# Pooling products of a tile issued between the second and third v group of the next tile

## The diff under test

The four pooling products of tile j-1 and the four ScalarE instructions that scale them become functions of their own. They are called, for j > 0, after v group 1 of tile j on TensorE and after the gelu of v group 1 on ScalarE; those of the last tile are called in the MLP, behind the first pass's eight groups of tile 0 (TensorE) and their relus (ScalarE). VectorE and GpSimd are left as they are.

```diff
--- before.py
+++ after.py
@@ pe_prog, even(l, j): behind each v group @@
                 ins.then_inc(*GRP.inc((l, "V", j, gi)))
+                if j > 0 and gi == 1:
+                    pool_products(l, j - 1)
@@ pe_prog, even(l, j): its end @@
                 ins.then_inc(*GRP.inc((l, "chunk", j, gi)))
+
+        def pool_products(l, j):
+            n = span(j, OUT0[l])[1]
             for g in range(4):
                 b = newbank((l, "poolw", j, g), AEV, (l, "yb", j, g))
                 w.wait_ge(DMX, (l, "pooled", j, g))
                 pe.matmul(PS(b, n), lhsT=POOLW(l, g), rhs=MX(4 + g, n), start=True, stop=True).then_inc(*GRP.inc((l, "poolw", j, g)))
@@ pe_prog, ffn(l) @@
                     if p == 0 and j == 0:
+                        if l % 2 == 0:
+                            pool_products(l, NT - 1)
                         norm(l, "ffn", 2)
                         if l % 2 == 0:
                             wout_even(l, NT - 1, range(KC))
@@ act_prog, even(l, j): behind each gelu @@
+                if j > 0 and gi == 1:
+                    pool_rows(l, j - 1)
@@ act_prog, even(l, j): its end @@
+
+        def pool_rows(l, j):
+            n = span(j, OUT0[l])[1]
             for g in range(4):
                 w.wait_ge(GRP, (l, "poolw", j, g))
                 w.wait_ge(TAB, "ptab")
                 act.activation(out=MX(4 + g, n), in_=PS(bank[(l, "poolw", j, g)], n), func=AF.Copy,
-                               scale=pt(C_BSC + i * 4 + g)).then_inc(*AEV.inc((l, "yb", j, g)))
+                               scale=pt(C_BSC + l // 2 * 4 + g)).then_inc(*AEV.inc((l, "yb", j, g)))
@@ act_prog, ffn(l) @@
+                    if l % 2 == 0 and p == 0 and j == 0:
+                        pool_rows(l, NT - 1)
```

## What the kernel has to compute

```python
def even_mixer(h, pos0, hist_pool, w_in, w_out, a_w_s, a_b_s, a_ln_g, a_ln_b, b_pool_w, b_scale):
    n, t, _ = h.shape
    z = h @ w_in
    a = jax.nn.gelu(z[..., :2 * A_WIDTH])
    u = a[..., :A_WIDTH]
    v = layer_norm(a[..., A_WIDTH:], a_ln_g, a_ln_b)
    ya = chunk_gating(u.reshape(n, t, A_HEADS, A_HEAD_DIM), v.reshape(n, t, A_HEADS, A_HEAD_DIM),
                      a_w_s, a_b_s).reshape(n, t, A_WIDTH)
    xb_ext = jnp.concatenate([hist_pool.astype(z.dtype), z[..., 2 * A_WIDTH:]], axis=1)
    pooled = multiscale_pool(xb_ext, pos0).astype(h.dtype).reshape(n, t, B_GROUPS, B_GROUP_DIM)
    yb = jnp.einsum("ntgc,gcd->ntgd", pooled, b_pool_w).reshape(n, t, B_WIDTH) * b_scale
    y = jnp.concatenate([ya, yb], axis=-1) @ w_out
    return y, v, xb_ext[:, -POOL_HIST:]
```

## Baseline

| what | value |
|---|---|
| median of 3 runs | 3321.37 us (3316.59 to 3358.48) |
| the profiled execution | 3321.04 us, span of its slowest core 3319.5 us |
| TensorE matmuls busy | 3021.5 us, 91% |
| VectorE busy | 1613.2 us, 49% |
| ScalarE busy | 957.4 us, 29% |
| GpSimd busy | 626.2 us, 19% |
| granted TensorE clock of the cores, mean | 0.963 to 0.967 |

### One profiled run, no edit

One profiled execution on the slowest core, in us unless ns is written; L12 is line 12 of the kernel. 1 busy time (PEld: TensorE's weight loads), 2 busy tenths in 40 slices (PEclk: granted clock), 3 DMA queues, 4 the chain that ended last, 5 costly groups with the idle time before them and its releaser, 6 DMA issues.

```text
span 3319.5 us, 46383 instructions; the slowest of 8 cores (3300.0 to 3319.5 us)
## 1 busy us (share of the span) xinstructions
PE 3021.5 (91%) x15834; PEld 1444.3 (44%) x15834; DVE 1613.2 (49%) x2752; ACT 957.4 (29%) x1626; POOL 626.2 (19%) x555
## 2 busy tenths in 40 slices
PE   2688999999777999999997999999978799999996
PEld 1233444444333444444443444554533345455453
DVE  2666533335344574343457654333534458434345
ACT  1443311113353242111234431111334324212123
POOL 2362200003321040000142340000133203100013
PEclk8799999999998999999998999999989899999998
DMA  8103131230523031130330051131152403023012
GB/s 186 36 1 52 26 51 22 30 52 1 99 92 73 13 52 24 29 51 1 51 57 12 1 77 27 25 52 26 26 89 78 97 14 52 9 44 52 8 32 102
DMA packets 115250, 151.14 MB, mean 46 GB/s; under 512 B 21328, under 2 KB 79568, under 8 KB 114768
## 3 DMA queue, kind: packets, MB, share of 16 engines
q0 software_dynamic: 76864, 96.85, 19.0%
q1 hardware_dynamic: 38160, 51.32, 5.2%
HBM read 227.20 MB, written 17.02 MB: 74 GB/s over the span
## 4 chain that ended last, share of the span: by engine, by line
PE 80%; DMA 7%; DVE 5%; POOL 3%; issue 2%; ACT 2%; another core or an unknown queue 1%; SPq 0%; DVEq 0%; POOLq 0%; ACTq 0%
PE ps L613 31%; PE ps L597 31%; PE ps L450 9%; PE ps L529 4%; DMA ws<-cscr 3%; PE ps L518 3%; POOL acc L1393 2%; PE ps L540 2%; DMA cscr<-ws 1%; PE ps L461 1%; DVE h_sb L938 1%; DMA ring<-btab 1%; POOL ws L1440 1%; DVE ws L1030 1%
## 5 line engine op out<-in xcount | busy, mean ns | idle before, releaser
L597 PE MATMUL ps<-h_sb,ring 128*128 128x512 bf16 (+4 forms) x5120 | 1048.2, 366 | 4.4 <-DMA ring<-w_ff 3.3
L613 PE MATMUL ps<-ws,ring 128*128 128x512 bf16 (+4 forms) x5120 | 1043.0, 364 | 0.0
L946 DVE TENSOR_TENSOR x_sb<-ps,x_sb 128x512 f32<-128x512 f32 (+4 forms) x880 | 521.3, 647 | 811.4 <-PE ps L613 687.6
L876 ACT ACTIVATE ws<-ps 128x512 f32<-128x512 f32 (+4 forms) x640 | 362.1, 568 | 1394.1 <-PE ps L597 1284.9
L597 PEld LDWEIGHTS ps<-h_sb,ring 128*128 128x128 bf16 x5120 | 502.6, 98 | 536.5 <-issue 8.9
L613 PEld LDWEIGHTS ps<-ws,ring 128*128 128x128 bf16 x5120 | 500.9, 98 | 529.7
L1304 DVE TENSOR_TENSOR ws<-ws 128x512 bf16<-128x512 f32 (+4 forms) x640 | 409.2, 653 | 450.6 <-ACT ws L876 449.6
L450 PE MATMUL ps<-h_sb,ring 128*128 128x512 bf16 (+6 forms) x2240 | 475.4, 372 | 65.9 <-ACT ws L725 43.5
L450 PEld LDWEIGHTS ps<-h_sb,ring 128*128 128x128 bf16 x2240 | 221.1, 100 | 311.5 <-issue 90.0
L1373 POOL DMA_DIRECT2D ring<-w_ff x64 | 52.7, 825 | 1435.8 <-PE ps L597 1186.6
L1393 POOL TENSOR_TENSOR acc<-acc,sqb 128x512 f32<-128x512 f32 (+6 forms) x240 | 290.1, 1209 | 93.4 <-ACT sqb L653 67.3
(11 more groups left out here) (113 smaller groups left out, 1142.2 us busy)
## 6 DMA issues: line engine op xcount, KB each, us to landing
ring<-w_ff POOLq DMA_DIRECT2D x64, 1024.0 KB, 9.1
ws<-cscr SPq DMA_DIRECT2D x40, 543.0 KB, 4.8
ring<-w_in_odd POOLq DMA_DIRECT2D x10, 1024.0 KB, 13.4
x_sb<-xin SPq DMA_DIRECT2D x4, 2048.0 KB, 20.0
yT<-ws SPq DMA_DIRECT2D x32, 256.0 KB, 2.1
ring<-w_in_even POOLq DMA_DIRECT2D x6, 1024.0 KB, 12.2
cscr<-ws SPq DMA_DIRECT2D x40, 136.0 KB
ring<-w_out_even POOLq DMA_DIRECT2D x4, 1024.0 KB, 28.6
```

Source lines behind the costliest of these rows:

```text
L597: ins = pe.matmul(PS(b, n), lhsT=RA(s, k, c % 4), rhs=hs(k, c0, n), start=(k == 0), stop=(k == KC - 1))
L613: ins = pe.matmul(PS(bs[o - o0], n), lhsT=RB(s, k % 4, o), rhs=ACTB(k, n), start=(k == 0), stop=(k == KC - 1))
L876: act.activation(out=RT(q, n), in_=PS(bank[(l, "1", p, j, c)], n), func=AF.Relu).then_inc(*AEV.inc((l, "relu", p, j, c)))
L946: dve.tensor_tensor(out=xs(o, c0, n), in0=PS(bank[(l, *name, "mm", j, o)], n), in1=xs(o, c0, n), op=ALU.add).then_inc(*XUP.inc((l, *name, ...
```

## Expected

TensorE was taken to bound the kernel, in step with VectorE and ScalarE around the change. 3321 + 14 (boundaries) + 2 (layer 0) - 3 (layer 2) = 3334 us, taken as 3331 for absorbed lateness; range 3316 to 3344.

## On the chip

The edit cost 0.88% of the run time.

The kernel with the change took 3347.53 us (median of 5 runs) against 3321.37 us before; the ratio is 1.0088, 95% interval 1.0056 to 1.012, about 29 us slower. The medians count every execution, the ratio only those in which no die ran at a lowered clock. The predicted direction held; the predicted 3331 us (+10) and the range up to 3344 us did not.

The account below looks back on a forecast made before the run.

Parts of the forecast that it names:

- The predicted direction: Whole kernel: slower, 3331 us against 3321, with 0.97 on staying within 2%.
- The mechanism: Tile boundaries: last product needs group 1's gelu, behind the third gated row; first scaled row frees v group 2's bank, about 215.1.
- The products' old waits: TensorE's waits for VectorE's pooled rows: 17.6 us over the run, all the change can win at its old place.
- the failed step: Tile boundaries: v groups end near 219.0 against 217.22, 1.8 us later; eight boundaries give +14 us.
- the one boundary that it read: Layer 0 near 209 us: TensorE stood 3.52 us before the last pooling product, then started the next tile's v groups.
- The row read for the four v groups: Layer 0's boundary near 209 us: the four v groups took 7.87 us and ended at 217.22.
- the two v groups behind the stall: Tile boundaries, after the first scaled row: two groups of 1.97 us, a quarter of 7.87 each, end near 219.0.
- lateness that later waits would absorb: Whole kernel: part of the lateness vanishes in later waits, so 3331 us was taken instead of the sum 3334.
- The last tile: Products behind the MLP's first eight groups: layer 0 +2 us with late weights, layer 2 -3 us from hidden waiting.
- the late release of the slab with the pooling weights: EC slab freed some 10 us later, successor needed only after 64 output products of 13.98 us: counted as nothing.
- The forecast for the other side: V groups' lateness absorbed by the later chain, 17.6 us of waits mostly won: about 3308 us; no separate chance given.

## Looking back

### Why the direction held and the size did not

**Main cause.** The kernel took 1.0088 of the time before, about 29 us more, most of it from a new wait. At each of the eight tile boundaries of the even layers, the products now sit between v groups, and v group 2 can't start until ScalarE has scaled the first row. ScalarE does that only behind the gelu of v group 1, which waits for VectorE's third gated row. With the change made at the boundaries alone the kernel took 1.0085 of the time before (interval 1.0065 to 1.0105), and TensorE's stretches there grew by 23.1 us, against 23.3 with the whole change. With the third and fourth product on other banks the wait moved to v group 2 (26.7 us in 8 waits on core 5) and the time stayed at 1.0093. With ScalarE's rows ahead of the gelus, and the products on the two banks that these rows free, 17.4 of the 23.3 us came back and the time fell to 1.0049.

**The mechanism was forecast.** The prediction named this chain: bank rotation, gelu of group 1, third gated row, first scaled row. It also had its length: it put v group 2 at 215.1 us, 11.7 behind the start of the gating products (203.44), and measured are 11.8 in the mean. Place by place that agreement is partly luck: the eight boundaries lie between 8.2 and 16.8, the one that it read at 9.3. The products' old waits did vanish, and the v groups start 21.4 us earlier in sum over the eight boundaries (mean over the cores: 4.0 us after the gating products before, 1.3 after).

**Its size was the failed step.** The prediction took 1.8 us per boundary, 14 us in all. Measured are 23.3 us, 2.9 per boundary. Over all cores, the output groups started 12.5 us behind the gating products before and 17.0 after, 4.4 us later; of this 1.6 us was made up before Z. The prediction had 13.8 and 15.6 at the one boundary that it read. There were two faults.

- That boundary, layer 0's third on core 5, the slowest core, was late already before: TensorE had just stood 3.52 us for a pooled row, a wait that the change could set against the new one. The other seven cores stood 0 to 0.6 us there. Only the fourth boundary of each layer had 3.5 us on every core, and the mean over all boundaries and cores was 1.7. This is 1.3 of the 2.6 us that are missing from 1.8 to 4.4. (The row read for the four v groups, 7.87 us, covers 30 of their 32 matmuls; all 32 took 8.30 us and ended at 217.65. The slip is 0.4 us and hardly moves the estimate.)
- It put the two v groups behind the stall at 1.97 us each, 3.9 together. Behind the stall the granted clock is lower (mean 0.68 over them, 1.00 before), and they took 5.3 us in the mean, 1.4 more; this is the other half. The first two took 4.2 us in place of 4.7, as no wait for a pooled row stands before them any more. All four took 9.5 us a boundary in place of 8.1, so 1.3 of the 4.4 us is the clock.

The prediction also took 3 us off its sum for lateness that later waits would absorb; what was made up is already in the 2.9.

**The last tile.** In layer 0 the prediction had +2 us, since the MLP's weights land late anyhow; measured +1.5, in line. In layer 2 it had -3 us, as no wait for weights was seen there; measured +4.1. TensorE came to the MLP 5.3 us earlier and then waited for its second slab, on core 5 for 7.38 us:

```profile
1938.80 1.08 PE L502 MATMUL ps<-ring,ws 128*64 128x128 bf16 x32
1939.42 1.67 POOL L1387 DMA_DIRECT2D ring<-w_ff  x2
1940.46 4.17 PE L602 MATMUL ps<-h_sb,ring 128*128 128x288 bf16 x32 [0.58 <-ACT ws L746]
1952.02 5.82 PE L602 MATMUL ps<-h_sb,ring 128*128 128x288 bf16 x32 [7.38 <-DMA ring<-w_ff]
1957.68 1.03 PE L511 MATMUL ps<-mix,ring 128*128 128x512 bf16 x4
```

Before, on the same core:

```profile
1922.44 1.67 POOL L1373 DMA_DIRECT2D ring<-w_ff  x2
1928.84 9.61 PE L597 MATMUL ps<-h_sb,ring 128*128 128x288 bf16 x64 [1.12 <-ACT mix L744]
```

The slab was asked for at 1939.42 and landed at 1951.8, and TensorE went on at 1952.02. Before, it stood for the pooled row ahead of the MLP and then passed from the first four groups to the next without such a wait. There was little to give away: by the trace the slab landed at 1933.4, 11.0 us after it was asked for, and the second four began at 1934.5. In both kernels GpSimd asks for it right behind its window sums, 0.6 us after the gating products start, so an earlier TensorE only waits longer for the same landing. A half that took 4.17 us took 5.82 behind the wait, and the four products and the wait for their rows now stand behind it. With the last tile alone moved, the kernel took 1.0021 of the time before. That the late release of the slab with the pooling weights would cost nothing was right: its user (L620) waits 0.0 us.

**Not foreseen.** Four banks taken inside the MLP shift its rotation of eight, so that the odd layer's first projection takes a bank that VectorE has yet to add to x: 1.8 us in each of two layers. The prediction had nothing for it. Moving the rotation on by four removed it.

**The sum.** 23.3 + 5.6 + 3.5 is 32.5 us with unrounded terms. The mean span of a core grew by 28.6 us in the profiled runs (3309.1 to 3337.7); the other 3.9 us lie in the remaining stretches, 2.3 of them ahead of the first gating products, where the two kernels do the same. The timed ratio gives 29.

**The forecast for the other side** (lateness absorbed, waits won) fell: 21.4 us of earlier v groups were turned into longer waits behind them. The same move without the coupling still came to 1.0049, and the last tile alone to 1.0021, so in that form too the boundaries gained nothing; 5.9 us in layer 0 are explained only in part.

### What to carry to other kernels

Work moved between two others brings its buffer rotation and its consumer's queue along: write down, for each buffer that it takes, which instruction frees it, and what stands ahead of that one in its engine's queue. Size a wait over every place and core where the code runs, not at the one where the profile shows the largest, since the others have no slack to set against it. And look at whoever shares the rotation later: four takes in the MLP's first pass cost 1.8 us some 520 us later, at the entry of the next layer.

### What the runs showed of the hardware

A wait that keeps TensorE mostly idle costs more than its length: behind the stalls two v groups took 5.07 to 5.30 us at the boundaries shown, against 3.61 with ScalarE's rows ahead of the gelus, where the waits before them were 0.20 to 0.82 us. Over all boundaries and cores they took 3.6 us before and 5.3 with the change, at mean granted clocks of 1.00 and 0.68.

GpSimd and VectorE slowed each other at the longest product wait of layer 0, on the slowest core of the change. VectorE's four window additions took 3.98 us while GpSimd summed squares, and 3.11 at the same step of the other cores:

```profile
209.10 3.98 DVE L1044 TENSOR_TENSOR ws<-ws 128x526 f32<-128x526 f32 x4
210.27 1.45 POOL L1407 TENSOR_TENSOR acc<-sqb 128x512 f32<-128x512 f32 x1 [1.97 <-ACT sqb L660]
```

The squares came before the products' rows in ScalarE's new order, so that the sum fell into the additions. The Trainium skill ("SBUF — State Buffer", section "SBUF: two separate sides") says that an operation of VectorE with two SBUF inputs and one of GpSimd that reads SBUF exclude each other on a shared port; by that rule, this trace agrees. At the boundaries of the change these additions were slowed so on this one core only, which explains 0.9 us of its time.
